# A hybrid decoder trunk: products of the last input unit behind the recurrence, output copies ahead of a unit's split, the convolution's gate

### Which function is being tuned?

```python
def reference(x, ...):                       # x: 1 x 256 x 1024, float32
    h = x
    for layer in range(2):
        z = _rms_norm(h, mix_norm_g[layer]) @ w_in[layer]
        za, zb, zc, zd = _split(z, SEGMENTS)
        ya = _mixer_dilated(za, ...)         # A: attention, needs q, k and v (v = the last unit pair of z)
        yb = _mixer_conv(zb, ...)            # B: u * sigmoid(gate), causal conv of 31 taps, LayerNorm, silu
        yc = _mixer_rwkv7(zc, ...)           # C: recurrence over tokens, LayerNorm, bonus, gate
        yd = _mixer_gla(zd, ...)             # D: chunked linear attention, RMS norm, gate
        y = jnp.concatenate([ya, yb, yc, yd], axis=-1)
        h = h + y @ w_out[layer]
        hn = _rms_norm(h, ffn_norm_g[layer])
        h = h + (_swiglu(hn, ...) if layer % 2 == 0 else _moe(hn, ...))
    return h
```

### What does the change do?

The products of units 22 and 23 leave the two places in the recurrence and go in four pieces (12 products each) behind the transposes of D's keys, the variance product of B, the sums of squares of A, and the state products of D. Bank 1 takes the two LayerNorm products of B. ScalarE copies this unit's result and makes the high parts of units 28 and 29 behind the exponentials of the norms. VectorE copies C's outputs ahead of the low part of unit 27, and makes the low parts of units 28 and 29 behind the split of C's outputs (`y_low`). The convolution waits no longer for `C_rh`.

```diff
--- before.py
+++ after.py
@@ -590,13 +590,12 @@
                     ins = act(WX[:, q, :, 0, :].rearrange("p t (m v) -> p t m v", m=2), w_part(0, q), ACT.Copy)
                 ins.then_inc(sem("C_wx0"), 1)
                 hi(e, unit(L, 21 + HELD))
-                zs_upto(L, 22, 24)
 
                 e.wait_ge(sem("C_var"), L + 1)
                 act(yc2, bank[6][:, :].rearrange("p (i s) -> p i s", i=2), ACT.Ln, bias=C("eps", 1, 2))\
                     .then_inc(sem("C_ln"), 1)
                 e.wait_ge(sem("B_var"), L + 1)
-                act(sqB, bank[4][:, :].rearrange("p (i s) -> p i s", i=2), ACT.Ln, bias=C("eps", 2, 3))\
+                act(sqB, bank[1][:, :].rearrange("p (i s) -> p i s", i=2), ACT.Ln, bias=C("eps", 2, 3))\
                     .then_inc(sem("B_ln"), 1)
                 e.wait_ge(sem("D_ktr"), L + 1)
                 act(kltok, bank[2][:, 0:S].rearrange("p (t c) -> p t c", t=T), ACT.Copy).then_inc(sem("D_ktok"), 1)
@@ -612,6 +611,7 @@
                         .then_inc(sem("A_rs"), 1)
                 e.wait_ge(sem("B_ln"), L + 1)
                 act(sqB, sqB, ACT.Exp, scale=-0.5).then_inc(sem("B_rs"), 1)
+                zs_upto(L, 22, 24)
                 y_high(L, 0, "y_C", L + 1)
 
                 e.wait_ge(sem("D_ms"), L + 1)
@@ -771,7 +771,7 @@
                     ins = mm(out_, a, b, start=start and n == 0, stop=stop_ and n == 2, skip_group_check=True)
                 return ins
 
-            def zs_upto(L, a, b, tiles=range(T)):
+            def zs_upto(L, a, b, tiles=range(T), ks=range(KD)):
 
                 for u in range(a, b):
                     if u - 1 in V_UNITS:
@@ -783,7 +783,7 @@
                     if u >= 2:
                         e.wait_ge(sem("z_out"), Z_UNITS * L + u - 1)
                     for t in tiles if rows else range(1):
-                        for k in range(KD):
+                        for k in ks:
                             if u == 0 and k % 2 == 0:
                                 e.wait_ge(sem("x_split"), 8 * L + k // 2 + 1)
                             c = slice(t * P, (t + 1) * P) if rows else slice(0, S)
@@ -791,7 +791,7 @@
                                  for a_ in (whi, wlo)]
                             o = bank[u % 2][:, t * GROUP:(t + 1) * GROUP] if rows else bank[u % 2][:, 0:S]
                             ins = three(o, w, [a_[:, k, c] for a_ in (xhi, xlo)], k == 0, k == KD - 1, not rows)
-                    if not rows or T - 1 in tiles:
+                    if not rows or (T - 1 in tiles and KD - 1 in ks):
                         ins.then_inc(sem("w_used"), 2 if rows else 1)
 
             def project(L, j):
@@ -801,6 +801,7 @@
 
                     e.wait_ge(sem("z_out"), Z_UNITS * (L + 1))
                     e.wait_ge(sem("A_ln"), 2 * (L + 1))
+                    e.wait_ge(sem("B_ln"), L + 1)
 
                 for i, tiles in ((0, (0, 1)), (1, (0, 1))) if j < 3 else ((0, (0,)), (1, (0,)), (0, (1,)), (1, (1,))):
                     n = unit(L, Z_UNITS + 2 * j + i)
@@ -914,8 +915,6 @@
                     ins = mm(bank[3 + i][:, (n % 4) * P:(n % 4 + 1) * P], XT[:, n, :],
                              bv_al(((t * PAIRS + i) * 2 + m) * HD), start=True, stop=True)
                 ins.then_inc(sem("C_w"), 1)
-                zs_upto(L, 22, 24, (0,))
-
                 e.wait_ge(sem("C_wx0"), L + 1)
                 e.wait_ge(sem("C_wx1"), L + 1)
                 for c in (1, 2):
@@ -946,7 +945,6 @@
                     ins = mm(bank[3][hd, i * S + t * P:i * S + (t + 1) * P], XAs[:, t, i, hd], mats[:, n, 1, :],
                              start=True, stop=True, skip_group_check=True)
                 ins.then_inc(sem("C_q"), 1)
-                zs_upto(L, 22, 24, (1,))
                 for c in (1, 2):
                     e.wait_ge(sem("C_fs"), 2 * L + c)
                     e.wait_ge(sem("C_st"), (NCH - 1) * L + c)
@@ -982,15 +980,17 @@
                 e.wait_ge(sem("C_oc"), L + 1)
                 mm(bank[5][:, :], blk, yC, start=True, stop=True).then_inc(sem("C_mean"), 1)
                 e.wait_ge(sem("B_acc"), L + 1)
-                mm(bank[3][:, :], blk, acc, start=True, stop=True).then_inc(sem("B_mean"), 1)
+                mm(bank[1][:, :], blk, acc, start=True, stop=True).then_inc(sem("B_mean"), 1)
                 e.wait_ge(sem("D_atts"), T * L + 1)
                 for t in range(T):
                     ins = e.transpose(bank[2][:, t * P:(t + 1) * P], kl[:, t * P:(t + 1) * P], ident)
                 ins.then_inc(sem("D_ktr"), 1)
+                zs_upto(L, 22, 24, (0,), range(0, 4))
                 e.wait_ge(sem("C_xc"), L + 1)
                 mm(bank[6][:, :], blk, yc2, start=True, stop=True).then_inc(sem("C_var"), 1)
                 e.wait_ge(sem("B_xc"), L + 1)
-                mm(bank[4][:, :], blk, sqB, start=True, stop=True).then_inc(sem("B_var"), 1)
+                mm(bank[1][:, :], blk, sqB, start=True, stop=True).then_inc(sem("B_var"), 1)
+                zs_upto(L, 22, 24, (0,), range(4, 8))
 
                 for n in range(2):
                     e.wait_ge(sem("A_sq"), 2 * L + n + 1)
@@ -999,13 +999,14 @@
                     mm(bank[5 + n][:, :], blk, sqA[:, 2 * n:2 * n + 2, :], start=True, stop=True)\
                         .then_inc(sem("A_ms"), 1)
 
+                zs_upto(L, 22, 24, (1,), range(0, 4))
                 e.wait_ge(sem("D_ktok"), L + 1)
                 e.wait_ge(sem("D_atts"), T * (L + 1))
                 for c in range(NCH - 1):
                     rows = slice((c % 2) * HD, (c % 2 + 1) * HD)
                     mm(con_D(c), kltok[rows, c // 2, :], vD[rows, c // 2, :], start=True, stop=True,
                        skip_group_check=True).then_inc(sem("D_con"), 1)
-                e.wait_ge(sem("B_ln"), L + 1)
+                zs_upto(L, 22, 24, (1,), range(4, 8))
                 for i in range(PAIRS):
                     for t in range(T):
                         for m in range(2):
@@ -1222,7 +1223,6 @@
                 e.wait_ge(sem("z_out"), Z_UNITS * L + UD0)
                 e.memset(hB[:, :, 0:CW - 1], 0.0)
                 e.wait_ge(sem("B_sig"), L + 1)
-                e.wait_ge(sem("C_rh"), L + 1)
                 ch(e.tensor_tensor(hB[:, :, CW - 1:], uB, gB, ALU.mult))
                 bias_ = V(L, "conv_b", 0, 2).unsqueeze(2).to_broadcast([P, PAIRS, S])
                 for j in range(CW):
@@ -1440,11 +1440,11 @@
                     .then_inc(sem("C_qs"), 1)
                 e.wait_ge(sem("C_ds"), 2 * L + 2)
                 next_state(2)
-                los(L, HELD + 21, HELD + 23)
                 for i in range(PAIRS):
                     e.wait_ge(sem("C_o"), 2 * L + i + 1)
                     ins = e.tensor_copy(yC[:, i, :], bank[O_BANK[i]][:, 0:S])
                 ins.then_inc(sem("C_oc"), 1)
+                los(L, HELD + 21, HELD + 22)
 
                 for t in range(T):
                     e.wait_ge(sem("D_att"), T * L + t + 1)
@@ -1456,9 +1456,8 @@
                 ch(tt(yC, yC, bank[5][:, :].rearrange("p (i s) -> p i s", i=2), ALU.subtract))
                 tt(yc2, yC, yC, ALU.mult).then_inc(sem("C_xc"), 1)
                 e.wait_ge(sem("B_mean"), L + 1)
-                ch(tt(acc, acc, bank[3][:, :].rearrange("p (i s) -> p i s", i=2), ALU.subtract))
+                ch(tt(acc, acc, bank[1][:, :].rearrange("p (i s) -> p i s", i=2), ALU.subtract))
                 tt(sqB, acc, acc, ALU.mult).then_inc(sem("B_xc"), 1)
-                los(L, HELD + 23, HELD + 24)
 
                 e.wait_ge(sem("D_con"), (NCH - 1) * (L + 1))
                 for c in range(NCH - 1):
@@ -1490,6 +1489,7 @@
                 ch(ins)
                 tt(sqD, oD, oD, ALU.mult).then_inc(sem("D_sq"), 1)
                 y_low(L, 0, "y_C", L + 1)
+                los(L, HELD + 22, HELD + 24)
 
                 e.wait_ge(sem("B_rs"), L + 1)
                 ch(tt(acc, acc, sqB, ALU.mult))
```

### What does the profiler show before the change?

The page is one execution under the profiler, slowest core; times in us unless marked ns, Lnnn a source line. Parts: engine busy times, 40 slices in busy tenths (PEclk is TensorE's granted clock), DMA queues, the critical chain, the costliest instruction groups (busy, mean ns, idle before and its releaser), DMA issues.

```text
span 1462.5 us, 22109 instructions
## 1 busy us (share of the span) xinstructions
PE 1365.0 (93%) x7094; PEld 1139.0 (78%) x7094; DVE 1131.6 (77%) x1363; ACT 896.2 (61%) x1214; POOL 179.5 (12%) x139
## 2 busy tenths in 40 slices
PE   7988889999989797889999999999999999999996
PEld 6878568888878784678878788788788787887884
DVE  5687756555466767569899898898998998988986
ACT  5521264444355212637878787877778787878775
POOL 0099400000001993000000000000000000000000
PEclk9999899999999998979999999999999999999998
DMA  8311225555342121239999989899999899998995
GB/s 320 109 64 58 87 101 187 187 181 190 133 153 78 68 78 58 101 130 349 345 331 355 351 328 350 324 373 334 339 354 346 329 357 356 322 351 323 372 334 209
DMA packets 97523, 355.25 MB, mean 243 GB/s; under 512 B 10960, under 2 KB 11360, under 8 KB 97344
## 3 DMA queue, kind: packets, MB, share of 16 engines
q1 hardware_dynamic: 97104, 352.99, 67.0%
q0 software_dynamic: 368, 1.57, 0.3%
HBM read 352.69 MB, written 1.84 MB: 242 GB/s over the span
## 4 chain that ended last, share of the span: by engine, by line
PE 86%; DVE 10%; ACT 2%; issue 1%; DMA 0%; SPq 0%; DVEq 0%; ACTq 0%
PE bank L771 72%; PE bank L1129 2%; DVE wlo L362 2%; PE bank L1079 2%; PE bank L906 1%; PE bank L899 1%; PE bank L1140 1%; PE bank L763 1%; DVE arena L1366 1%; DVE arena L1410 1%; PE bank L889 0%; PE bank L1199 0%; DVE arena L1391 0%; DVE xsq L1262 0%; ACT xsq L480 0%
## 5 line engine op out<-in xcount | busy, mean ns | idle before, releaser
L362 DVE TENSOR_TENSOR wlo<-raw,whi 128x1024 fp32r<-128x1024 f32 x464 | 572.3, 1255 | 84.5 <-ACT whi L357 80.3
L357 ACT ACTIVATE whi<-raw 128x1024 fp32r<-128x1024 f32 x464 | 488.2, 1059 | 168.8 <-DMA raw<-in_wst 85.9
L771 PE MATMUL bank<-whi,xhi 128*128 128x512 f32 (+1 forms) x1008 | 400.0, 397 | 4.1 <-DVE xlo L1291 2.6
L771 PE MATMUL bank<-whi,xlo 128*128 128x512 f32 (+1 forms) x1008 | 388.2, 385 | 0.0
L771 PE MATMUL bank<-wlo,xhi 128*128 128x512 f32 (+1 forms) x1008 | 386.2, 383 | 0.0
L362 DVE TENSOR_TENSOR wlo<-arena,whi 128x1024 fp32r<-128x1024 f32 x200 | 243.6, 1222 | 76.2 <-ACT whi L357 73.7
L357 ACT ACTIVATE whi<-arena 128x1024 fp32r<-128x1024 f32 x200 | 210.6, 1058 | 66.3 <-PE bank L771 58.8
L771 PEld LDWEIGHTS bank<-whi,xhi 128*128 128x128 f32 x1008 | 189.7, 188 | 40.9 <-DVE xlo L1291 3.9
L771 PEld LDWEIGHTS bank<-whi,xlo 128*128 128x128 f32 x1008 | 189.5, 188 | 39.1
L771 PEld LDWEIGHTS bank<-wlo,xhi 128*128 128x128 f32 x1008 | 190.1, 189 | 34.9 <-issue 1.0
L771 PE MATMUL bank<-whi,hthi 128*128 128x512 f32 x440 | 174.6, 397 | 8.9 <-DVE htlo L1551 8.9
(11 more groups left out here) (269 smaller groups left out, 1327.6 us busy)
## 6 DMA issues: line engine op xcount, KB each, us to landing
raw<-in_wst SPq DMA_DIRECT2D x464, 512.0 KB, 5.1
arena<-in_wst SPq DMA_DIRECT2D x200, 512.0 KB, 5.0
con<-in_cons SPq DMA_DIRECT2D x1, 1414.0 KB, 10.7
h<-in_x SPq DMA_DIRECT2D x1, 1024.0 KB, 5.1
out_h<-h SPq DMA_DIRECT2D x1, 1024.0 KB, 4.9
lor<-in_lora SPq DMA_DIRECT2D x1, 768.0 KB, 12.1
ext_dram<-arena POOLq DMA_DIRECT2D x1, 768.0 KB, 6.5
bias<-ext_dram POOLq DMA_DIRECT2D x1, 512.0 KB, 5.1
```

The costliest lines, as they stand in the source:

```text
L357: e.activation(whi[:, n % HELD, :], landing(n), ACT.Copy).then_inc(sem("w_high"), 1)
L362: e.tensor_tensor(wlo[:, n % HELD, :], landing(n), whi[:, n % HELD, :].bitcast(F32), ALU.subtract).then_inc(sem("w_split"), 1)
L771: ins = mm(out_, a, b, start=start and n == 0, stop=stop_ and n == 2, skip_group_check=True)
```

### What were the times without the change?

| what | before |
|---|---|
| time, median of 3 runs | 1464.91 us (1462.59 to 1465.64) |
| the profiled execution: its own time | 1464.33 us |
| its span in the trace | 1462.5 us |
| TensorE busy | 1365.0 us (93%) |
| VectorE busy | 1131.6 us (77%) |
| ScalarE busy | 896.2 us (61%) |
| GpSimd busy | 179.5 us (12%) |
| chain that ended last, by engine | PE 86%, DVE 10%, ACT 2%, issue 1% |
| granted TensorE clock over the span | 0.973 |

### What did the forecast say?

The prediction took the TensorE-VectorE chain of small steps in each layer's recurrence, with value products in its middle, as the bound. Sum: 1.0 + 3.9 - 0.5 = 4.4 us gained, so 1460.5 us, range 1457 to 1464.5.

### What happened to the run time?

The kernel now needs 0.55% more time.

The changed kernel takes 1472.96 us, median of four runs (1470.62 to 1475.0), against 1464.45 us for the kernel before, also the median of four in the same comparison. The ratio is 1.0055, with a 95% interval of 1.004 to 1.007: slower by about 8 us. The profiled execution of the changed kernel took 1470.62 us, so its trace shows 6.3 us of the difference.

What follows compares the result with a forecast made beforehand.

Steps and rivals of the forecast that it cites:

- 1.0 us won in layer 0 and 3.9 us in layer 1 behind the recurrence: Behind the recurrence: gain left at the first scores after two late low parts, 1.0 us in layer 0, 3.9 in layer 1.
- 0.5 us for contention: Whole kernel: some 0.5 us of the gain was taken off for contention.
- secures the gain and adds little: Convolution on GpSimd: begun some 10 us sooner, it ends before the earlier LayerNorm of B asks for it.
- The strongest way to a slower kernel: Preparation of the recurrence: earlier convolution slows VectorE by 3 us a layer, late low parts hide nowhere; about 1468.5 us; slower 0.09.
- the last step of the state: Recurrence of each layer: with two halves of the value unit taken out, the last state step comes 5.0 us sooner.
- the copy of C's outputs: VectorE behind the recurrence: one low part follows the copy and two stand much later, so it comes over 7 us sooner.
- D's state: Behind the recurrence: TensorE sets this point, three pieces stand ahead; 3.4 us left in layer 0, 4.4 us in layer 1.
- The two late low parts: VectorE behind C's split: about 2.4 us, paid in full in layer 0, mostly hidden in waits in layer 1.

### Why was the prediction wrong?

The forecast was 1460.5 us with a range of 1457 to 1464.5 us; the kernel took 1472.96 us and is slower than before. The forecast counted 1.0 us won in layer 0 and 3.9 us in layer 1 behind the recurrence, took off 0.5 us for contention between VectorE and GpSimd, and said that the earlier convolution "secures the gain and adds little". Here `C_rh` is the last product of VectorE's preparation of the recurrence (line 1357), the levels are the passes of TensorE products that follow (lines 899 to 907), and `C_w` is the group of products behind them.

**The main cause is the removed gate.** The convolution on GpSimd now starts at 59.3 us of layer 0, beside the chain of small VectorE instructions that prepares the recurrence, and slows them: a subtraction of 128x512 from 0.69 to 1.35 us, two scans from 1.27 to 2.12 us (2.96 us in layer 1), three products of 128x512 from 0.69 us to between 1.4 and 1.6 us (layer 0). With only this gate taken out, the kernel before went from 1465.47 to 1472.44 us (ratio 1.0042, 1.0028 to 1.0056). With only this gate put back, the changed kernel took 1463.71 us. With the gate out but one tap of the convolution in place of 31, the preparation was slow only while GpSimd ran, and each 128x512 instruction behind that took its 0.69 us again.

The Trainium skill, page "SBUF — State Buffer", section "Who interferes with whom", says that a VectorE instruction with two SBUF inputs contends with a GpSimd instruction that reads SBUF. The trace agrees: a `tensor_tensor` of two SBUF inputs went from 0.69 to 1.42 us, and a `scalar_tensor_tensor` of the same size that reads a PSUM bank for one of them stayed at 0.69 us. It is not always VectorE that pays: the product for `C_rh`, with two SBUF inputs too, began at 74.21 us, 0.01 us ahead of a GpSimd addition, and kept its 0.69 us, while that addition took 1.81 us (1.27 us where nothing met it).

**The failed step: contention as a term of 0.5 us.** The product behind which `C_rh` stands starts 5.2 us late in layer 0, and the products behind `C_w`, at the end of the recurrence's levels, 3.0 us late, since TensorE had some 2.3 us to spare ahead of it. In layer 1, counted from that layer's own start, these are 6.5 and 9.3 us. The sum, 12.3 us, is what the term came to in these two traces, in place of 0.5 us. Less the 4.0 us won behind `C_w` it gives, to a tenth, the 8.4 us by which layer 1 ended late. The size varies: with the gate alone taken out layer 0 lost 7.1 us and not 3.0 us up to `C_w`, in instructions that are the same. The strongest way to a slower kernel had been named, the earlier convolution slowing the preparation by 3 us a layer, with 1468.5 us; this layer 0 did that, layer 1 three times as much. It was given 9 in 100, and neither that nor the 0.5 us was worked out from a row. The rows priced began at 142 us, and the convolution now starts at 59.3 us. Nothing in the trace before had VectorE's preparation and GpSimd side by side, but it did show the price: the low parts of weights took 2.0 us beside GpSimd in the recurrence and 1.22 us without it, and they too subtract two SBUF operands.

**Layer 1's 9.3 us have three parts.** Layer 1 starts 3.05 us late, which is left out here. The products that wait for `C_rh` start 4.2 us late against that (478.20 and 470.91 us, less 3.05). Up to the first pass of the recurrence's levels 1.1 us are added, and 4.0 us in the levels. Of these 4.0, VectorE has 1.9: the products for mixer D at line 1405 take 1.40 us for 0.34 us, those at line 1410 4.84 us for 4.01 us. TensorE has the other 2.1. Chain of waits after, then before, layer 1, the third pass of the levels (start us, us, what):

```profile
531.96 1.16 PE bank L900 x8
533.12 1.71 PE bank L907 x8
534.84 1.71 PE bank L900 x8
536.54 0.89 PE bank L907 x8
```

```profile
521.24 1.16 PE bank L899 x8
522.40 0.89 PE bank L906 x8
523.29 0.89 PE bank L899 x8
524.19 0.89 PE bank L906 x8
```

The same eight products take 0.89 us at the level of 2.4 GHz and 1.71 us at that of 1.2 GHz: the granted clock was 1.00 from 522.4 to 525.0 us before and 0.51 from 533.1 to 536.5 us after. Windows over the levels of layer 1, of the changed kernel and of the kernel before (us, busy time of TensorE, its weight loads, VectorE, ScalarE and GpSimd with counts, granted clock, DMA share, GB/s):

```profile
498.70:553.20 54.50, 42.62 (x322) 41.69 (x320) 39.98 (x45) 7.08 (x12) 49.81 (x39) 0.91 0.14 49
```

```profile
490.30:540.80 50.50, 40.52 (x322) 39.59 (x320) 36.50 (x45) 7.08 (x12) 47.67 (x37) 0.93 0.16 53
```

The work is the same, 322 products and 45 instructions of VectorE, at 2.1 us more of TensorE and 3.5 us more of VectorE. From the scans to the first product behind `C_rh`, TensorE stood idle for 3.5 of 16.5 us after and for none of 12.3 us before. It fell to the lower level in three passes of the levels, before the change in the first one alone. That the one brought the other is argued, not shown, and some 1.5 of these 2.1 us may not be the change's. From the first product behind `C_rh` to `C_w` the kernel before took 69.9 us in layer 1, at a granted clock of 0.95, and 71.5 us in layer 0, at 0.93. The changed kernel with the old gate back, whose preparation is undisturbed, took 71.4 us at 0.93 in both layers. Against that kernel, each layer counted from its own start, `C_w` is 3.4 us late in layer 0 and 7.8 us in layer 1, 11.2 us in all.

**The gain behind the recurrence: the parts were right, and half of its size is the reordering's.** From `C_w` to the residual sum, layer 0 took 67.87 us before and 67.85 us after, layer 1 69.40 and 65.43 us. That is 0.0 and 4.0 us for the forecast of 1.0 and 3.9 us. Counted from `C_w`, the last step of the state came 4.6 us sooner (forecast 5.0), the copy of C's outputs 7.1 us (over 7), and D's state 2.75 us in layer 0 and 3.7 us in layer 1 (3.4 and 4.4), where the pieces on TensorE had given part of it back. The two late low parts took 2.35 us in layer 0, while most of them hid in VectorE's waits in layer 1. So 0.5 us was left at the first exponential of the scores in layer 0, and it was gone at the residual sum, over a stretch with a granted clock of 0.93 in place of 1.00.

But with only the gate taken out and nothing reordered, layer 1 took 67.57 us for the same stretch, already 1.8 us less than before: the two low parts ahead of the copy of C's outputs took 3.19 us in place of 4.19 us, as GpSimd was done by then, and the other 0.8 us came behind the first exponential, where nothing had been changed. So the reordering by itself won 2.1 us in layer 1 and nothing in layer 0. The medians do not show even that: 1472.44 us with the gate alone taken out and 1472.96 us with the whole change, each with an interval of some 2 us to either side. Layer 1's 4.0 us meet the forecast's 3.9 us, but the 0.8 us in it has no cause shown and no term of the forecast, so that much of the agreement is luck.

**"That secures the gain": right that the old gate is too late for the new order.** With the old gate back, the mean product of mixer B waited 1.41 us for the convolution in layer 0, and the chain ran through GpSimd up to 160.1 us; layer 1 had the same gap. From `C_w` to the residual sum that kernel took 68.64 and 67.14 us, 0.8 us more than before in layer 0 and 2.3 us less in layer 1. The medians are 1463.71 against 1465.47 us, a gain of 1.8 us with an interval that still holds no change. A start in the middle of the preparation gave 1467.34 us. Other places for the gate were not tried.

### What carries over to other kernels?

Before an engine off the critical path is started earlier, list what runs beside it in the new stretch, and price each VectorE instruction with two SBUF inputs at its duration beside a busy GpSimd, from the same trace, not at its quiet one (here a low part took 2.0 us and not 1.2 us). A gate that looks like a needless wait may be what keeps two engines apart. And where a helper's work is nearly as long as the main chain, both ends count: here it disturbed the preparation when it began early and held up the LayerNorm when it began late.

### What did the runs show of the hardware?

The convolution costs far more than its own waits. With one tap in place of 31 and all else of the changed kernel the time fell by 27.9 us against the kernel before, to 1437.62 us; some 2 us of that may be the reordering's, and 1.8 us of it lay ahead of the convolution (the scans start at 58.06 us, before at 59.83 us). Windows of 60 us each over the recurrence's levels in layer 0, of the kernel before and of the one with one tap (columns as in the windows above):

```profile
83.00:143.00 60.00, 49.53 (x381) 47.80 (x379) 44.72 (x52) 12.00 (x20) 56.63 (x44) 0.91 0.18 62
```

```profile
82.00:142.00 60.00, 57.07 (x502) 53.99 (x501) 39.93 (x66) 13.49 (x23) 0.00 (x0) 1.00 0.26 88
```

In the same 60 us VectorE was through 66 instructions in 39.93 us, in place of 52 in 44.72 us, and TensorE, busy for 57.07 us in place of 49.53 us, ran at the full granted clock of 1.00 in place of 0.91. So in these runs the contention between VectorE and GpSimd went together with a lower clock of a third engine. Which of the two slowed TensorE more, the waits or the clock, was not separated.

The slowed instructions do not take a fixed factor. The same two scans took 1.27 us alone and 2.12 or 2.96 us beside GpSimd, and a `tensor_scalar` of 128x8 (line 1355) went from 0.17 to 1.0 us in layer 0 and 1.23 us in layer 1: a short instruction pays about as much as a long one. In layer 0 it ended at 74.17 us and the GpSimd product beside it at 74.15 us, which looks like waiting for the other engine's instruction to end, not like sharing. It reads a single input from SBUF, so counting two-input instructions alone would have missed it.
